# Moving half of a modulation sum from token mixing into the FFN that needs it

## The chip, the cores and the metric

The kernel runs on one core of a Trainium2 chip. The metric is the device time of one execution in microseconds; the time before is the median of three runs.

## The reference

A trunk of two layers (DEPTH) works on x of 256 tokens by 1024 channels, float32. Each layer has three sub-layers: a SwiGLU FFN, a token mixing of three attentions in parallel, and a second SwiGLU FFN. Every sub-layer is wrapped in the same way, with shift, scale and gate that come from a vector c through a matrix ada_w of 1024 by 9216 per layer (three vectors of 1024 for each of three sub-layers):

```
c_act = silu(c)
mod = (c_act @ ada_w[l] + ada_b[l]).reshape(bsz, N_SUB, 3, D_MODEL)
h = rms_norm(x, ln_pre[i]) * (1 + scale) + shift
x = x + res_w * gate * rms_norm(fn(h), ln_post[i])
```

Mixing is one combined input projection, eight sliding-window heads with sinks, eight heads of compressed, selected and windowed attention, eight stick-breaking heads, three gated branch projections added up, and an output projection.

## The kernel before

All products of weights run on TensorE (PE) in float32r as three matmuls (high by high, low by high, high by low). So each unit of weights (128 partitions by 2048 columns, 1 MB) goes through a pipeline: SyncE (SP) loads it into one of three raw buffers, ScalarE (ACT) rounds it into a high half (`hi_parts`, L576), VectorE (DVE) subtracts for the low half (`lo_parts`, L862), and TensorE uses both. The order of the work on each engine is written out by hand, with semaphores between engines.

An FFN has 11 steps of 256 hidden channels, each with three units: two for gate and up, one for down. Mixing has 36 units and as many steps: 0 to 13 project to queries, keys and values, 14 to 31 are branches (three units each: two of merge gate, one of branch), 32 to 35 the output projection. At step p VectorE makes the low half of unit p + 4 (AHEAD). Some of mixing's steps (JOB_STEPS: 5 to 8, 11 to 21, 23, 24, 26) also carry attention jobs, two per step: scores on TensorE, row maxima on VectorE, exponentials on ScalarE, scaling, a transpose through PSUM, a copy by ScalarE (L707), and the product with the values. The stick-breaking jobs (steps 19 to 26) have products on VectorE (L1098 to L1102), sums by TensorE (L1537 to L1539), a mask on VectorE (`mask`, L1118) and an exponential. A pair of heads ends with a high half by ScalarE (L714) and a low half by VectorE (L1126), and in VectorE's order a step begins with that low half, then the masks, later the low half of the weights, and last, where there is one, a modulation sum. TensorE waits ahead of units 22 and 25 until the masks of four and of eight stick-breaking jobs are done, since a branch product takes a PSUM bank that they read.

The modulation product c_act @ ada_w isn't done by TensorE's units. SP loads rows of ada_w, and VectorE multiplies each with its c_act and adds (`ada_sum` in the FFNs, L1035 and L1039; in mixing L1335 and L1338); TensorE then adds over the partitions with a matrix of ones, eight column blocks for 1024 columns, 16 matmuls in the trace (`sum_cols`, L1372). Which columns are summed where:

- first FFN, steps 2 to 9: 4096 columns (mixing's three vectors and the second FFN's shift), 512 a step, eight instructions a step;
- mixing: 2048 columns (the second FFN's scale and gate), one block of 128 rows on each of eight steps, the table MIX_ADA of (buffer, step of SP's load, step of VectorE's sum). TensorE turns the scale into columns at the end of unit 29 and the gate at the opening of the second FFN;
- second FFN of layer 0, steps 2 to 9: 3072 columns (layer 1's first FFN), 384 a step. Layer 1's second FFN has none.

The gate is scaled on VectorE (`gate`), turned by TensorE (`gate_row`) and copied (`gate_turned`), on steps 3 and 4 of each FFN; it is needed at the FFN's end.

Of the kernel before, what the change touches and what calls it, by code (L numbers as in the profile page):

```python
# [47 lines left out]
WIDE = 64  # L48


ADA_COLS = (4 * D, 3 * D)
MIX_ADA = ((0, 16, 12), (0, 20, 15), (0, 23, 18), (1, 25, 20), (0, 26, 21), (1, 28, 23), (0, 29, 24), (1, 31, 26))


def mix_ada_at(column, v):
# [60 lines left out]
def trunk_program(nc, A, out):  # L116
    ctx = ExitStack()
    with ctx:
# [75 lines left out]


        job_z = [region(5120, 3 * P), cmp_p[:, 0:12, :].rearrange("p a b -> p (a b)")]
        mix_acc = region(1024, 2 * D)
        mix_acc_cols = region(0, 3 * D)
        mix_raw = [region(3072, 2 * D), region(5632, 2 * D)]
        w1 = region(0, 2, 16, P)  # L200
        mg = region(0, TOK, 512)
        hbuf = region(10240, KC, S)
# [122 lines left out]
        def mods_before(l, s):  # L325

            return l * 4 * NSUB + (3, 7, 11, 15)[s]
# [41 lines left out]

            return l * LAYER_UNITS + k  # L370

        def ada_width(f):

            return ADA_COLS[f] // ADA_STEPS

        def ada_view(f, half):

            w = ada_width(f)
            at = 2 * MOD + half * 4 * w
            return arena[:, at:at + 4 * w].rearrange("p (c n) -> p c n", n=w)  # L380

# [56 lines left out]
        def _(sp):  # L438
# [52 lines left out]
            def ffn(l, f):  # L491
                k0 = f * (FFN_UNITS + MIX_UNITS)
                start = l == 0 and f == 0
                def ada_load(j, half):
                    if f == 0 or l < DEPTH - 1:
                        ada_half_load(j, half)

                def ada_half_load(j, half):
                    w = ada_width(f)
                    lw, col = (l, MOD) if f == 0 else ((l + 1) % DEPTH, 0)  # L500

                    sp.wait_ge(ada_sums, ada_before(l, f, j) + 4 * half - 4 + SUMS_AHEAD)
                    sp.dma_start(ada_view(f, half),
                                 A["ada_w"][lw, 4 * P * half:4 * P * half + 4 * P, col + (j - 1) * w:col + j * w]
                                 .rearrange("(c p) n -> p c n", p=P)).then_inc(ada_half[half], 16)

                for q in range(3 if start else 0, FFN_UNITS):
                    load(l, k0 + q)
                    if start and 6 <= q < 10:
                        first_gate(q - 2)  # L510
                    if start and q == 11:
                        sp.wait_ge(gate_sums, 6)
                    if start and q == 12:
                        sp.wait_ge(gate_sums, 8)
                    if q >= 11 and q % 3 == 2:
                        ada_load((q - 8) // 3, 0)
                    if q >= 12 and q % 3 == 0:
                        ada_load((q - 9) // 3, 1)
                    if q == FFN_UNITS - 1:
                        ada_load(ADA_STEPS, 1)  # L520

            for l in range(DEPTH):
                ffn(l, 0)

                for v in range(MIX_UNITS):
                    load(l, FFN_UNITS + v)
                    if v == 6:
                        sp.wait_ge(cols_ps, l * 6 + 3)
                        for e in range(2):
                            rows = A["cmp_w1"][l, e].rearrange("(c p) h -> p c h", p=P)  # L530
                            for half in range(2):
                                cs = slice(8 * half, 8 * half + 8)
                                sp.dma_start(w1[:, e, cs], rows[:, cs]).then_inc(w1_in, 16)  # L533
                        for e in range(2):
                            sp.dma_start(w2k[:, e, :], A["cmp_w2"][l, 0]).then_inc(w1_in, 16)
                        sp.dma_start(g_raw[:, :, :], A["w_in"][l, :, GATE_COL:GATE_COL + 24].rearrange("(c p) n -> p c n", p=P)).then_inc(bg_in, 16)
                        sp.wait_ge(h_ps, (l * NSUB + 1) * 4 + 4)
                        sp.dma_start(w2v, A["cmp_w2"][l, 1]).then_inc(w1_in, 16)
                    k = mix_ada_at(1, v)
                    if k is not None:  # L540
                        b = MIX_ADA[k][0]
                        if mix_ada_turn(k):
                            last = max(i for i in range(k) if MIX_ADA[i][0] == b)
                            sp.wait_ge(mix_sums, l * KC + last + 1)
                        else:

                            sp.wait_ge(sc_done, l * NJ + (8, 24)[b])
                        sp.dma_start(mix_raw[b], A["ada_w"][l, k * P:k * P + P, 2 * MOD + D:3 * MOD]).then_inc(mix_ada[b], 16)
                ffn(l, 1)
            for t in range(TOK):  # L550
                sp.wait_ge(x_done, DEPTH * NSUB * TOK + t + 1)
# [299 lines left out]
        def _(dve):  # L851
# [125 lines left out]
            def ffn(l, f):  # L977
# [32 lines left out]
                def loop_step(j):  # L1010

                    def sums(pair):
                        if j < ADA_FIRST and l == 0 and f == 0:
                            gate_sum(4 * j + pair)
                        if (j, pair) == (3, 0):
                            dve.wait_ge(cols_ps, l * 6 + 1 + 4 * f)
                            gate(l, 2 * f, 2 * KC)
                        if (j, pair) == (4, 0):
                            gate_turned(2 * f, l * 3 + 1 + 2 * f)
                        if 0 <= j - ADA_FIRST < ADA_STEPS and (f == 0 or l < DEPTH - 1):  # L1020
                            ada_sum(j - ADA_FIRST + 1, pair)
                    step(j, lambda i: lo_parts(l, k0 + 3 * j + AHEAD + i), sums)

                def ada_sum(j, pair):

                    w = ada_width(f)
                    acc = ada_acc[:, (j - 1) * w:j * w]
                    half = pair // 2
                    src = ada_view(f, half)
                    if pair % 2 == 0:  # L1030
                        dve.wait_ge(ada_half[half], ((l * 2 + f) * ADA_STEPS + j) * 16)
                    for c in (2 * (pair % 2), 2 * (pair % 2) + 1):
# [17 lines left out]
                def modulation(i):  # L1050
# [9 lines left out]
                        gate_copy(l, 2)  # L1060
                    if i == 3 and l < DEPTH - 1:
                        dve.wait_ge(cols_ps, l * 6 + 6)
                        shift(l + 1, 0, 0)
                        gain(l + 1, 0, KC)

                step(FSTEPS - 1, next_units, modulation)

# [287 lines left out]
        def _(pe):  # L1355
# [47 lines left out]
            def ffn(l, f):  # L1403
# [48 lines left out]
                first = l == 0 and f == 0  # L1452
                if not first:
                    h_columns(l, 2 * f, 0)
                if f == 1:
                    sum_cols(mix_acc_cols, 2 * KC, KC, mods_before(l, 2))
                elif l:
                    sum_cols(ada_acc, 2 * KC, KC, mods_before(l, 0))
                gate_up(k0, 0, 0, 0, first=True)
                gate_up(k0 + 1, 1, 0, 0, first=True, between=None if first else lambda: h_columns(l, 2 * f, 1))  # L1460
                gate_up(k0, 0, 0, 1, first=True)
# [1 line left out]
                for j in range(1, FSTEPS):  # L1463
# [3 lines left out]
                    if first and j == 3:  # L1467
                        pe.wait_ge(gate_sums, KC)
                        sum_cols(ada_acc, 2 * KC, KC, 0)
                    if j == 4:  # L1470
                        gate_row(2 * f, l * 3 + 1 + 2 * f)
                    for t in range(TOK):
                        gate_up(k0 + 3 * j, 1, j, t)
# [7 lines left out]
                    sum_cols(ada_acc, 0, 2 * KC, mods_before(l, 0) + 1)  # L1481
                elif l < DEPTH - 1:
                    pe.wait_ge(ada_sums, ada_before(l + 1, 0, 1) + SUMS_AHEAD)
                    sum_cols(ada_acc, 0, 2 * KC, mods_before(l, 2) + 1)
                gate_rows_out(l, 2 * f)
                down(k0 + FFN_UNITS - 1, FSTEPS - 1, 0)
                down(k0 + FFN_UNITS - 2, FSTEPS - 2, 1)
# [384 lines left out]
```

## Time and profile before

| | |
|---|---|
| median of 3 runs | 1439.09 us (1438.53 to 1440.38) |
| profiled execution | 1436.26 us, span 1434.5 us |
| TensorE matmul busy | 1362.8 us, 95% |
| VectorE busy | 1002.8 us, 70% |
| ScalarE busy | 696.1 us, 49% |
| mean granted TensorE clock | 0.982 |
| read from HBM | 298 MB, 208 GB/s over the span |

The span runs from the first to the last instruction of the profiled execution, whose own time is a little longer. Matmuls are pipelined, so their durations overlap: back to back, one of 512 columns follows the other after 0.23 us though each is listed with 0.39. The granted clock is a share of 2.4 GHz; 0.50 is 1.2 GHz.

### The profile page before, as it was taken

How to read it: one execution, taken by the hardware profiler on the slowest of the kernel's cores; microseconds unless marked ns; L12 is line 12 of the kernel's file. 1: busy time of each engine (PE TensorE's matmuls, PEld its weight loads, DVE VectorE, ACT ScalarE, POOL GpSimd, SP SyncE). 2: the span in 40 equal slices, each digit the busy share in tenths (PEclk: the TensorE clock that was granted, in tenths of full speed). 3: DMA queues.
4: the chain of work that ended last, by engine and by line, in shares of the span. 5: the costliest groups of instructions: out<-in, count | busy, mean ns of one | idle time of the engine just before them, and what ended most of it. 6: DMA issues, size and time to landing. Idle time of an engine off the chain costs nothing.

```text
span 1434.5 us, 18690 instructions
## 1 busy us (share of the span) xinstructions
PE 1362.8 (95%) x7413; PEld 1145.1 (80%) x7413; DVE 1002.8 (70%) x1459; ACT 696.1 (49%) x997; POOL 1.2 (0%) x9
## 2 busy tenths in 40 slices
PE   2799999999999999999999999999999999999998
PEld 2688888989777787888888888899887778788886
DVE  5777886586887757677766787666788876654543
ACT  2534435554666447343465434374455654644442
POOL 0000000000000000000000000000000000000000
PEclk9799999999999999999999999999999999999999
DMA  9998984744455553888828899647335555275550
GB/s 335 332 325 295 312 303 146 211 121 145 148 190 192 177 176 123 288 286 272 275 77 284 305 318 309 220 120 210 132 107 174 195 186 177 85 239 194 187 176 30
DMA packets 207815, 300.30 MB, mean 209 GB/s; under 512 B 11847, under 2 KB 153935, under 8 KB 205680
## 3 DMA queue, kind: packets, MB, share of 16 engines
q1 hardware_dynamic: 204760, 296.49, 62.1%
q10 hardware_dynamic: 2968, 2.62, 0.6%
q8 instruction: 59, 0.97, 0.3%
q14 instruction: 28, 0.23, 0.0%
HBM read 298.00 MB, written 1.07 MB: 208 GB/s over the span
## 4 chain that ended last, share of the span: by engine, by line
PE 66%; DVE 15%; ACT 10%; issue 5%; DMA 3%; SPq 2%; DVEq 0%; ACTq 0%
PE ps L1359 20%; PE ps L1361 20%; PE ps L1360 20%; DVE w_lo L862 4%; ACT w_hi L576 4%; PE ps L1372 1%; DMA arena<-in_ada_w 1%; PE ps L1434 1%; ACT arena L694 1%; DVE arena L1338 1%; DMA w_raw<-in_w_in 1%; SPq L533 1%; PE ps L1753 1%; PE ps L1399 1%; DVE x L946 1%
## 5 line engine op out<-in xcount | busy, mean ns | idle before, releaser
L862 DVE TENSOR_TENSOR w_lo<-w_raw,w_hi 128x2048 fp32r<-128x2048 f32 x204 | 466.5, 2289 | 178.7 <-ACT w_hi L576 177.5
L576 ACT ACTIVATE w_hi<-w_raw 128x2048 fp32r<-128x2048 f32 x204 | 389.5, 1910 | 195.6 <-PE ps L1361 156.7
L1359 PE MATMUL ps<-w_hi,h_hi 128*128 128x512 f32 (+2 forms) x1056 | 407.0, 385 | 6.7 <-DVE h_lo L914 6.1
L1361 PE MATMUL ps<-w_hi,h_lo 128*128 128x512 f32 (+2 forms) x1056 | 399.7, 379 | 0.0
L1360 PE MATMUL ps<-w_lo,h_hi 128*128 128x512 f32 (+2 forms) x1056 | 399.3, 378 | 0.0
L1359 PEld LDWEIGHTS ps<-w_hi,h_hi 128*128 128x128 f32 x1056 | 200.0, 189 | 44.7 <-issue 6.3
L1361 PEld LDWEIGHTS ps<-w_hi,h_lo 128*128 128x128 f32 x1056 | 199.9, 189 | 37.7
L1360 PEld LDWEIGHTS ps<-w_lo,h_hi 128*128 128x128 f32 x1056 | 200.3, 190 | 34.5
L1359 PE MATMUL ps<-w_hi,act_hi 128*128 128x512 f32 x480 | 191.6, 399 | 9.1 <-DVE arena L1118 9.1
L1360 PE MATMUL ps<-w_lo,act_hi 128*128 128x512 f32 x480 | 190.0, 396 | 0.0
L1361 PE MATMUL ps<-w_hi,act_lo 128*128 128x512 f32 x480 | 189.9, 396 | 0.0
L1039 DVE SCALAR_TENSOR_TENSOR arena<-arena,c_act 128x512 f32<-128x512 f32 (+1 forms) x168 | 118.3, 704 | 3.4
L1359 PEld LDWEIGHTS ps<-w_hi,act_hi 128*128 128x128 f32 x480 | 92.0, 192 | 29.3 <-issue 10.0
L1361 PEld LDWEIGHTS ps<-w_hi,act_lo 128*128 128x128 f32 x480 | 91.9, 191 | 19.6
L1360 PEld LDWEIGHTS ps<-w_lo,act_hi 128*128 128x128 f32 x480 | 92.2, 192 | 19.0
L663 ACT ACTIVATE act_hi<-ps 128x512 fp32r<-128x512 f32 x44 | 26.3, 597 | 147.4 <-PE ps L1434 147.4
L1359 PE MATMUL ps<-h_hi,w_hi 128*128 128x256 f32 x336 | 97.2, 289 | 0.0
L1360 PE MATMUL ps<-h_lo,w_hi 128*128 128x256 f32 x336 | 95.5, 284 | 0.0
L1361 PE MATMUL ps<-h_hi,w_lo 128*128 128x256 f32 x336 | 95.3, 284 | 0.0
L992 DVE TENSOR_TENSOR act_lo<-ps,act_hi 128x512 fp32r<-128x512 f32 x44 | 30.4, 690 | 82.2 <-ACT act_hi L663 82.2
L657 ACT ACTIVATE arena<-ps 128x256 f32<-128x256 f32 x88 | 33.8, 384 | 105.4 <-PE ps L1361 105.3
L1359 PEld LDWEIGHTS ps<-h_hi,w_hi 128*128 128x128 f32 x336 | 65.0, 193 | 0.3
(201 smaller groups left out, 1309.9 us busy)
## 6 DMA issues: line engine op xcount, KB each, us to landing
w_raw<-in_w_in SPq DMA_DIRECT2D x104, 512.0 KB, 4.7
arena<-in_ada_w SPq DMA_DIRECT2D x48, 1024.0 KB, 7.3
w_raw<-in_ffn_w_gate SPq DMA_DIRECT2D x88, 512.0 KB, 4.0
w_raw<-in_ffn_w_up SPq DMA_DIRECT2D x88, 512.0 KB, 5.1
w_raw<-in_ffn_w_down SPq DMA_DIRECT2D x88, 512.0 KB, 4.6
arena<-in_ada_w SPq DMA_DIRECT2D x24, 512.0 KB, 6.6
w_raw<-in_w_branch SPq DMA_DIRECT2D x24, 512.0 KB, 4.7
arena<-in_ada_w SPq DMA_DIRECT2D x16, 768.0 KB, 6.6
```

The lines of the kernel that those rows point to most:

```text
L533: sp.dma_start(w1[:, e, cs], rows[:, cs]).then_inc(w1_in, 16)
L576: act.activation(w_hi[:, u % RING, :], w_raw[:, u % RAW, :], ACT.Copy).then_inc(hi_ready, 1)
L657: act.activation(ffn_s[:, t, :], ps[:, GU + t, 0:FB], ACT.Silu).then_inc(silu_done, 1)
L663: act.activation(act_hi[:, 0, 2 * (j % 2):2 * (j % 2) + 2, :], ps[:, TB, :].rearrange("p (a b) -> p a b", b=S), ACT.Copy).then_inc(ahi_rea ...
L694: act.activation(job_p[:, b, P:3 * P], job_s[:, b, P:3 * P], ACT.Exp, bias=st[:, 3:4], accum_out=st[:, 5:6]).then_inc(front_done, 1)
L862: dve.tensor_tensor(w_lo[:, u % RING, :], w_raw[:, u % RAW, :], w_hi[:, u % RING, :].bitcast(F32), ALU.subtract).then_inc(lo_ready, 1)
L946: dve.scalar_tensor_tensor(out=x[:, t, :], in0=xs[:, t, :], scalar=stat[:, 4 + t:5 + t], in1=x[:, t, :], op0=ALU.mult, op1=ALU.add).then_i ...
L992: dve.tensor_tensor(act_lo[:, 0, 2 * (j % 2):2 * (j % 2) + 2, :], ps[:, TB, :].rearrange("p (a b) -> p a b", b=S), act_hi[:, 0, 2 * (j % 2 ...
L1039: ins = dve.scalar_tensor_tensor(out=acc, in0=src[:, c], scalar=c_act[:, k:k + 1], in1=acc, op0=ALU.mult, op1=ALU.add)
L1359: pe.matmul(out_, lh, rh, start=first, stop=False, skip_group_check=True)
L1360: pe.matmul(out_, lh, rl, start=False, stop=False, skip_group_check=True)
L1361: return pe.matmul(out_, ll, rh, start=False, stop=last, skip_group_check=True)
```

## The change

The second FFN's gate is no longer summed in mixing but on the second FFN's own steps 2 and 3, in both layers. In layer 0 the 3072 columns for layer 1 follow on steps 4 to 9. All sums in FFNs are of 512 columns. Mixing sums only the scale, 1024 columns, in one eighth of the rows on each of steps 12, 14, 16, 18, 22, 25, 27 and 28, where it had 2048 columns on 12, 15, 18, 20, 21, 23, 24 and 26. TensorE turns the gate's sums into columns on step 5 of the second FFN and no longer at its opening; the gate is scaled and turned three and four steps later there. The total read from ada_w stays as it is.

```diff
-ADA_COLS = (4 * D, 3 * D)
-MIX_ADA = ((0, 16, 12), (0, 20, 15), (0, 23, 18), (1, 25, 20), (0, 26, 21), (1, 28, 23), (0, 29, 24), (1, 31, 26))
+ADA_WIDTH = D // 2
+ADA_GATE = D // ADA_WIDTH
+MIX_ADA = ((0, 16, 12), (1, 17, 14), (0, 20, 16), (1, 22, 18), (0, 24, 22), (1, 26, 25), (0, 30, 27), (1, 33, 28))
...
-        mix_acc = region(1024, 2 * D)
-        mix_acc_cols = region(0, 3 * D)
-        mix_raw = [region(3072, 2 * D), region(5632, 2 * D)]
+        mix_acc = region(1024, D)
+        mix_acc_cols = region(0, 2 * D)
+        mix_raw = [region(3072, D), region(4096, D)]
...
+        def ada_steps(l, f):
+
+            return ADA_GATE if l == DEPTH - 1 and f == 1 else ADA_STEPS
+
+        def ada_source(l, f, j):
+
+            c0 = (j - 1) * ADA_WIDTH
+            if f == 0:
+                return l, MOD + c0
+            return (l, 2 * MOD + 2 * D + c0) if c0 < D else (l + 1, c0 - D)
...
-                    if f == 0 or l < DEPTH - 1:
+                    if j <= ada_steps(l, f):
                         ada_half_load(j, half)
...
-                            sp.wait_ge(sc_done, l * NJ + (8, 24)[b])
-                        sp.dma_start(mix_raw[b], A["ada_w"][l, k * P:k * P + P, 2 * MOD + D:3 * MOD]).then_inc(mix_ada[b], 16)
+                            sp.wait_ge(sc_done, l * NJ + HEADS)
+                        sp.dma_start(mix_raw[b], A["ada_w"][l, k * P:k * P + P, 2 * MOD + D:2 * MOD + 2 * D]).then_inc(mix_ada[b], 16)
...
-                        if (j, pair) == (3, 0):
+                        if (j, pair) == (3 + 3 * f, 0):
                             dve.wait_ge(cols_ps, l * 6 + 1 + 4 * f)
-                            gate(l, 2 * f, 2 * KC)
-                        if (j, pair) == (4, 0):
+                            gate(l, 2 * f, 0 if f else 2 * KC + KC * l)
+                        if (j, pair) == (4 + 4 * f, 0):
                             gate_turned(2 * f, l * 3 + 1 + 2 * f)
-                        if 0 <= j - ADA_FIRST < ADA_STEPS and (f == 0 or l < DEPTH - 1):
+                        if 0 <= j - ADA_FIRST < ada_steps(l, f):
                             ada_sum(j - ADA_FIRST + 1, pair)
...
-                if f == 1:
-                    sum_cols(mix_acc_cols, 2 * KC, KC, mods_before(l, 2))
-                elif l:
-                    sum_cols(ada_acc, 2 * KC, KC, mods_before(l, 0))
+                if f == 0 and l:
+                    sum_cols(ada_acc, 3 * KC, KC, mods_before(l, 0))
...
+                    if f == 1 and j == 5:
+                        pe.wait_ge(ada_sums, ada_before(l, 1, 1 + ADA_GATE) + SUMS_AHEAD)
+                        sum_cols(ada_acc, 0, KC, mods_before(l, 2))
-                    if j == 4:
+                    if j == 4 + 3 * f:
                         gate_row(2 * f, l * 3 + 1 + 2 * f)
```

## Rows read from the trace of the kernel before

**Rows 1.** The page's busy time, share of the span and instructions of each engine

```profile
PE 1362.8 (95%) x7413; PEld 1145.1 (80%) x7413; DVE 1002.8 (70%) x1459; ACT 696.1 (49%) x997; POOL 1.2 (0%) x9
```

**Rows 2.** Busy us (count) of each engine in FFN 1, layer 0; then clock, DMA

```profile
70.00:220.00 150.00, 150.00 (x687) 124.50 (x686) 119.67 (x122) 59.99 (x53) 0.00 (x0) 1.00 0.91 311
```

**Rows 3.** TensorE's waits: who for whom, us in total, times, longest

```profile
PE ps L1543 <- ACT arena L707: 9.7, 12, 1.8
...
PE ps L1359 <- DVE arena L1118: 9.1, 4, 2.5
```

**Rows 4.** TensorE's timeline, steps 16 to 18: start, us, instruction, idle ahead

```profile
400.51 0.65 PE L1564 MATMUL ps<-arena 128*64 128x256 f32 x4 [0.44 <-ACT arena L707]
...
403.77 0.52 PE L1543 MATMUL ps<-ident,arena 128*128 128x128 f32 x3 [1.04 <-ACT arena L707]
...
412.91 0.52 PE L1543 MATMUL ps<-ident,arena 128*128 128x128 f32 x3 [0.42 <-ACT arena L707]
```

**Rows 5.** TensorE's timeline, the first matmul of units 22 and 25

```profile
443.56 0.47 PE L1359 MATMUL ps<-w_hi,act_hi 128*128 128x512 f32 x1 [2.07 <-DVE arena L1118]
...
471.87 0.66 PE L1359 MATMUL ps<-w_hi,act_hi 128*128 128x512 f32 x1 [2.47 <-DVE arena L1118]
```

**Rows 6.** Stretches with busy us and granted clock behind these waits, and earlier

```profile
444.00:449.00 5.00, 5.00 (x17) 3.92 (x16) 2.73 (x3) 4.50 (x7) 0.00 (x0) 0.66 0.00 0
...
472.00:477.00 5.00, 5.00 (x16) 3.92 (x17) 3.35 (x2) 3.31 (x3) 0.00 (x0) 0.66 0.01 0
...
400.00:404.00 4.00, 2.52 (x22) 1.75 (x22) 2.76 (x11) 3.62 (x8) 0.00 (x0) 1.00 0.00 0
```

**Rows 7.** VectorE's timeline, sums L1338 of steps 20, 23 and what follows

```profile
439.80 2.35 DVE L1338 SCALAR_TENSOR_TENSOR arena<-arena,c_act 128x2048 f32<-128x2048 f32 x1
...
442.07 0.41 DVE L1126 TENSOR_TENSOR act_lo<-ps,act_hi 128x256 fp32r<-128x256 f32 x1
...
468.12 2.34 DVE L1338 SCALAR_TENSOR_TENSOR arena<-arena,c_act 128x2048 f32<-128x2048 f32 x1
...
470.38 0.41 DVE L1126 TENSOR_TENSOR act_lo<-ps,act_hi 128x256 fp32r<-128x256 f32 x1
```

**Rows 8.** ScalarE's timeline, the high halves of the pairs' outputs

```profile
440.36 0.36 ACT L714 ACTIVATE act_hi<-ps 128x256 fp32r<-128x256 f32 x1
...
468.67 0.37 ACT L714 ACTIVATE act_hi<-ps 128x256 fp32r<-128x256 f32 x1
```

**Rows 9.** VectorE's groups by form: shapes, count, busy us, mean ns

```profile
L1039 DVE SCALAR_TENSOR_TENSOR arena<-arena,c_act 128x512 f32<-128x512 f32 x112 | 83.8, 748 | 2.3
...
L1039 DVE SCALAR_TENSOR_TENSOR arena<-arena,c_act 128x384 f32<-128x384 f32 x56 | 34.5, 615 | 1.1
...
L1338 DVE SCALAR_TENSOR_TENSOR arena<-arena,c_act 128x2048 f32<-128x2048 f32 x14 | 32.8, 2345 | 0.0
...
L1162 DVE SCALAR_TENSOR_TENSOR arena<-arena,c_act 128x1024 f32<-128x1024 f32 x14 | 18.0, 1284 | 4.3 <-DMA arena<-in_ada_w 3.4
```

**Rows 10.** TensorE's timeline, end of unit 29

```profile
501.86 1.89 PE L1372 MATMUL ps<-ones,arena 128*128 128x64 f32 x16
```

**Rows 11.** VectorE's timeline, low halves of units 30, 31 and 32

```profile
487.72 2.29 DVE L862 TENSOR_TENSOR w_lo<-w_raw,w_hi 128x2048 fp32r<-128x2048 f32 x1 [1.38 <-ACT w_hi L576]
...
493.60 2.29 DVE L862 TENSOR_TENSOR w_lo<-w_raw,w_hi 128x2048 fp32r<-128x2048 f32 x1 [1.33 <-ACT w_hi L576]
...
498.63 2.29 DVE L862 TENSOR_TENSOR w_lo<-w_raw,w_hi 128x2048 fp32r<-128x2048 f32 x1
```

**Rows 12.** DMA issues: count, KB each, median us from issue to landing

```profile
arena<-in_ada_w SPq DMA_DIRECT2D x24, 512.0 KB, 6.6
```

**Rows 13.** The chain in order of time, inside layer 0's first FFN

```profile
101.44 1.73 PE ps L1372 x16
```

**Rows 14.** All engines' timeline, opening of layer 0's second FFN

```profile
545.03 0.42 DVE L914 TENSOR_TENSOR h_lo<-arena,h_hi 128x256 fp32r<-128x256 f32 x1 [0.17 <-ACT h_hi L619]
...
545.60 0.47 PE L1359 MATMUL ps<-w_hi,h_hi 128*128 128x512 f32 x1
```

More of the change, by code:

```diff
@@ L370, in unit_of, with ada_view @@
             return l * LAYER_UNITS + k
[L372 to L378, printed above, removed]
+        def ada_steps(l, f):
[5 more added lines that the diff above has]
+            return (l, 2 * MOD + 2 * D + c0) if c0 < D else (l + 1, c0 - D)
+        def ada_view(half):
+            w = ADA_WIDTH
             at = 2 * MOD + half * 4 * w
@@ L494, in ada_load @@
                 def ada_load(j, half):
-                    if f == 0 or l < DEPTH - 1:
+                    if j <= ada_steps(l, f):
                         ada_half_load(j, half)
                 def ada_half_load(j, half):
-                    w = ada_width(f)
-                    lw, col = (l, MOD) if f == 0 else ((l + 1) % DEPTH, 0)
+                    lw, col = ada_source(l, f, j)
                     sp.wait_ge(ada_sums, ada_before(l, f, j) + 4 * half - 4 + SUMS_AHEAD)
-                    sp.dma_start(ada_view(f, half),
-                                 A["ada_w"][lw, 4 * P * half:4 * P * half + 4 * P, col + (j - 1) * w:col + j * w]
+                    sp.dma_start(ada_view(half),
+                                 A["ada_w"][lw, 4 * P * half:4 * P * half + 4 * P, col:col + ADA_WIDTH]
                                  .rearrange("(c p) n -> p c n", p=P)).then_inc(ada_half[half], 16)
@@ L1024, in ada_sum @@
                 def ada_sum(j, pair):
-                    w = ada_width(f)
-                    acc = ada_acc[:, (j - 1) * w:j * w]
+                    acc = ada_acc[:, (j - 1) * ADA_WIDTH:j * ADA_WIDTH]
                     half = pair // 2
-                    src = ada_view(f, half)
+                    src = ada_view(half)
                     if pair % 2 == 0:
@@ L1062, in modulation @@
                         dve.wait_ge(cols_ps, l * 6 + 6)
-                        shift(l + 1, 0, 0)
-                        gain(l + 1, 0, KC)
+                        shift(l + 1, 0, KC)
+                        gain(l + 1, 0, 2 * KC)
                 step(FSTEPS - 1, next_units, modulation)
@@ L1483, in ffn @@
                     pe.wait_ge(ada_sums, ada_before(l + 1, 0, 1) + SUMS_AHEAD)
-                    sum_cols(ada_acc, 0, 2 * KC, mods_before(l, 2) + 1)
+                    sum_cols(ada_acc, KC, 2 * KC, mods_before(l, 2) + 1)
                 gate_rows_out(l, 2 * f)
```

## The prediction

> **What bounds the kernel now.** The page comes first: TensorE (PE) is busy 95% of the span [rows 1], so time can come only from what it idles, from the speed at which it runs, or from work taken off it. The chain of waits confirms it for the FFNs: there the chain is one matmul after the other, and TensorE is busy 150 of 150 us while VectorE (DVE) has about 30 us to spare [rows 2]. The list of TensorE's waits comes next. Two of its entries lie in mixing: 9.7 us behind ScalarE's (ACT's) copies of the jobs (L707), and 9.1 us, in only four waits, behind VectorE's masks of the stick-breaking jobs (L1118) [rows 3]. Layer 0's timeline places them: three small idles of steps 16 to 18, 1.9 us together [rows 4], and two large ones, 2.07 us ahead of unit 22 and 2.47 us ahead of unit 25 [rows 5]. The four waits, 9.1 us, are twice these two: layer 1 repeats them, so I work out one layer and double it.
>
> Each large idle is followed by a slow stretch: over 444 to 449 us and over 472 to 477 us the granted clock averages 0.66, which is some 3.4 us at 1.2 instead of 2.4 GHz; 5.0 x 0.34 = 1.7 us are lost each time. The 1.5 us of idle inside 400 to 404 us are not followed by one, and the clock there is 1.00 [rows 6].
>
> **Mixing, the wait at unit 22.** VectorE's step 20 ends with a sum of 2048 columns at 439.80, and the next instruction, the low half of a pair's output (L1126), starts at 442.07, without idle before it [rows 7]. Its input, ScalarE's L714, was ready at 440.36 + 0.36 = 440.72 [rows 8]. So the sum ends last there. With no sum on step 20, L1126 and the two masks behind it can start 1.35 us earlier; then ScalarE is late next, and TensorE still idles some 0.7 us. Gain 1.35; bounds 0 (something else holds the masks) and the whole 2.07.
>
> **The wait at unit 25.** The same picture: sum of step 23 at 468.12, L1126 at 470.38, L714 ready at 468.67 + 0.37 = 469.04 [rows 7, 8]: 1.34 us. Against it stands the new sum on step 22, which lies ahead of the masks of step 23 and so of the loop mask, exponential, high half, low half that feeds step 24. It costs between nothing (the sum of 2.35 us on step 21 goes, so VectorE comes early) and its own 1.2 us. I take 0.45, nearer to nothing for that reason: net gain 0.9, bounds 0 and 2.47.
>
> **Steps 12 to 18.** A sum of 1024 columns holds VectorE for 1.28 us by the setup's sums of that size, 1.2 from start to start; one of 2048 2.35, or 2.26 from start to start [rows 9]. The first, which only multiplies, falls from 1.2 to 0.7 (estimate, halved beside its fixed part). VectorE then stands, against before, at -0.5 after step 12, +0.7 after step 14 and -1.6 after step 15. That removes the 0.44 + 1.04 us of idle which followed step 15's sum. But step 16 now adds 1.2, so step 17 begins only 0.4 us earlier, and TensorE, 1.5 us ahead, idles some 1.1 us more at step 18's copies, where it had idled 0.42 [rows 4]. 0.4 us stay. Step 18's sum is 1.07 shorter, which takes another 0.25 from the small waits behind it (estimate). Gain 0.65; bounds a loss of 1.2 (step 16's sum wholly on the path) and a gain of 1.9, all the idle of [rows 4].
>
> **The slow stretches.** If the idles at units 22 and 25 shrink to about 0.7 and 1.2 us, below the 2.07 that was followed by half speed, both stretches go: 2 x 1.7 = 3.4 us per layer. Bounds 0 and 3.4. Unit 25 is the less sure: 0.7 and 0.4 us of idle stand shortly ahead of it.
>
> **The end of mixing.** TensorE needs all eight sums at the end of unit 29, where it turns them into columns, at 501.86 [rows 10]. The eighth moves from step 26 to step 28, the seventh from 24 to 27, both into VectorE's run from low half 31 (493.60) through four merges to low half 32, which starts at 498.63 [rows 11] and ends near 500.9. That leaves 0.95 us of slack; two sums add 2.4; TensorE waits 1.4 us. Bounds 0 and 1.5. Queued behind the wait is unit 30, so the whole array stands; on VectorE the scale and low half 33 come as much later. The transfer for the last sum is issued behind unit 33's weights, which wait for low half 30, done near 490: with 1.4 us of issue and the 6.6 us that a transfer of 512 KB into this area took [rows 12] it lands at 498, 2.9 us before it is wanted. The other transfers have longer, and the sums that free their buffers are done before SP comes to them, so nothing behind them in SP's queue is held.
>
> **The FFNs.** Eight columns' sums (16 matmuls L1372) took 1.73 us on the chain where they stand inside an FFN's loop [rows 13]. They now stand in the second FFN's step 5, where nothing idles: +1.73 per layer. At that FFN's opening they were free: its first matmul starts at 545.60, while VectorE's first low quarter of h starts at 545.03 and takes 0.42 [rows 14]; removing them there gives 0.1 (bounds 0 and 1.73). Net +1.65.
>
> The VectorE sums of the second FFN grow from 384 to 512 columns in layer 0: 0.748 - 0.615 = 0.13 us each [rows 9], 64 of them, some 8 us. In layer 1, 16 of 0.75 are new, some 11 us with the shorter first ones. I cost them at nothing: the first FFN carries eight sums of 512 on every one of these steps, with the same loads, and TensorE idles nowhere in it [rows 2]. The cover is about 30 us in 150, or 3 us a step; beyond it each us would count. The gate's scaling and turning on steps 6 to 8 keeps its distance to what TensorE asks for.
>
> One rule speaks against the change. Where a sum costs 2.35 us at 2048 columns and 1.28 at 1024 [rows 9], halving it saves less than half; over the kernel mixing loses about 16 us of VectorE time and the FFNs gain about 19. The Trainium skill (VectorE: DVE Perf Modes, section on the fixed extra latency of SBUF sources) says the same of all such instructions, that a fixed cost is paid per instruction, and so advises fewer and larger ones. By that rule the kernel would be 3 us slower; by the rows the added time lies where VectorE has spare time. It is the fourth rival.
>
> **New idles and the clock.** The 1.4 us ahead of the columns at unit 29, and the FFN's opening, where 0.7 us of idle, the transposes and now about 1.6 us of idle follow each other, are new. I count one slow stretch from them in the two layers: +0.85 per layer; bounds 0 and 3.4. The Trainium skill (TensorE: Matmul & The Clock Gate, What's actually happening) says that the gate's watch runs freely and does not start with the kernel, so that the same idle can meet it differently from run to run.
>
> **Sum.** Per layer -1.35 - 0.9 - 0.65 - 3.4 + 1.4 + 1.65 + 0.85 = -2.4; twice, -4.8 us. The profiled execution took 1436.26 us (span 1434.5 and 1.8 around it), so 1431.5 of its kind; the median of the runs is 2.8 us above it, which gives 1434.3, 0.33% less. Without the clock the sum would be +0.15 per layer: work moved costs what the shorter waits give. The forecast is one about the slow stretches.
>
> **Rivals.**
> - All four old slow stretches go and no new one comes: 2 x (-2.4 - 0.85) = -6.5, 1432.6 us. For it: idles of 1.5 us at 400 us cost no clock [rows 6]. Against: four new places.
> - The clock gives nothing back on balance (unit 25's stretches stay, or new ones replace the old): 0 to 1 of four returned, +0.3 to -1.4, so 1437.7 to 1439.4. For it: unit 25 keeps three idles close together.
> - Slower: the masks at units 22 and 25 are not freed, because ScalarE's L714 comes as much later as the sum is gone. The point from which it decides is 1.3 us; short of it the gain shrinks in proportion. Then neither idle nor clock comes back, and -0.65 + 1.4 + 1.65 = +2.4 per layer: 1443.9 us. Against it: L714 follows ScalarE's own work, which nothing here lengthens [rows 8].
> - Slower by VectorE's total: the second FFN's steps become VectorE's, +3 us or more at 1442. Against it: [rows 2].
>
> **How the numbers follow.** The forecast 0.46 (own range 1433.5 to 1436.0: two or three stretches returned on balance), all clear 0.12, clock returns nothing 0.28, masks not freed 0.10, VectorE's total 0.04. A measurement tells about 0.2%, 2.9 us, from no change: faster 0.58, same 0.28, slower 0.14. The range reaches from beyond the all-clear case, with 0.8 us more a layer from steps 12 to 18, 1431.0, to the end of the third case, 1439.6.
>
> **What would show it.** No idle above 1 us ahead of unit 22 and about 1.2 ahead of unit 25 (step right), about 2 at either (wrong); the granted clock 1.00 in the 5 us behind both; about 1.4 us of wait on VectorE's sum ahead of the columns at unit 29; 16 column matmuls in the second FFN's step 5, 1.73 us, and a first matmul of that FFN that starts no earlier against its h; no TensorE wait on low halves in the second FFN. The forecast is wrong if the clock still falls behind units 22 or 25, if it falls in new places more than once, or if idles of steps 14 to 18 grow beyond 2 us.

## The result and the profile after

The changed kernel took 1430.92 us in the median (1430.23 to 1433.77, five runs) against 1439.23 for the kernel before in the same comparison (1438.53 to 1441.12, five runs): ratio 0.9941, interval 0.9927 to 0.9956. The forecast was 1434.3 with a range from 1431.0, so the direction was right and the median lies 0.08 us below the range. The profiled execution took 1430.92 us (span 1429.1) where that of before took 1436.26 (span 1434.5): 5.3 us less, where the forecast, made against that execution, had 4.8. The median fell by 8.3.

The page's busy times, after; they answer to [rows 1]:

```profile
PE 1355.6 (95%) x7413; PEld 1139.4 (80%) x7413; DVE 1005.9 (70%) x1475; ACT 695.6 (49%) x997; POOL 1.2 (0%) x9
```

TensorE is busy 7.2 us less with the same 7413 matmuls: they ran faster, at a mean granted clock of 0.987 in place of 0.982. VectorE has 3.1 us more work in 16 more instructions.

TensorE's waits after (who for whom, us in total, times, longest) answer to [rows 3]. The lines of the code have moved by six or seven: L1550 is L1543 of before and L714 its L707; L1365 is L1359, L1124 is L1118, L921 is L914.

```profile
PE ps L1550 <- ACT arena L714: 11.6, 12, 1.8
...
PE ps L1365 <- DVE h_lo L921: 9.6, 8, 2.4
...
PE ps L1365 <- DVE arena L1124: 3.8, 4, 1.2
...
PE ps L1378 <- DVE arena L1344: 2.4, 2, 1.2
```

The masks' wait fell from 9.1 to 3.8 us, four times as before. A new entry, 2.4 in two waits, is the sum ahead of unit 29's columns. The wait for h at the FFNs' openings was 6.1 in six waits in the kernel before and is 9.6 in eight: the gate's columns no longer fill it.

TensorE's timeline after (start, us, instruction, idle ahead): the first matmuls of units 22 and 25 in layer 0, where [rows 5] have 2.07 and 2.47.

```profile
444.05 0.47 PE L1365 MATMUL ps<-w_hi,act_hi 128*128 128x512 f32 x1 [0.74 <-DVE arena L1124]
...
469.70 0.47 PE L1365 MATMUL ps<-w_hi,act_hi 128*128 128x512 f32 x1 [1.17 <-DVE arena L1124]
```

Layer 1 has 0.74 and 1.16. The windows behind the two (stretch, length, busy us and count of PE, PEld, DVE, ACT, POOL, then granted clock, DMA share, GB/s), where [rows 6] show a clock of 0.66:

```profile
444.80:449.80 5.00, 5.00 (x23) 4.13 (x22) 3.29 (x4) 3.90 (x6) 0.00 (x0) 1.00 0.00 0
471.00:476.00 5.00, 5.00 (x24) 4.14 (x23) 4.15 (x4) 2.66 (x4) 0.00 (x0) 1.00 0.16 34
```

In these 5 us TensorE got through 23 and 24 matmuls. The five microseconds behind layer 1's two units are at 1.00 as well.

VectorE's timeline after, the low half of a pair on steps 20 and 23 (L1126 of before, [rows 7]):

```profile
442.25 0.42 DVE L1132 TENSOR_TENSOR act_lo<-ps,act_hi 128x256 fp32r<-128x256 f32 x1 [0.87 <-ACT act_hi L721]
...
468.20 0.42 DVE L1132 TENSOR_TENSOR act_lo<-ps,act_hi 128x256 fp32r<-128x256 f32 x1 [0.87 <-ACT act_hi L721]
```

In the kernel before VectorE came to it late, straight from the sum. Now it stands 0.87 us waiting for ScalarE's high half: ScalarE is what is late next, as the forecast said, and it did not come later by as much as the sum was gone.

The copies of steps 16 to 18 on TensorE, where [rows 4] have 0.44, 1.04 and 0.42:

```profile
404.89 0.52 PE L1550 MATMUL ps<-ident,arena 128*128 128x128 f32 x3 [0.44 <-ACT arena L714]
415.24 0.52 PE L1550 MATMUL ps<-ident,arena 128*128 128x128 f32 x3 [1.64 <-ACT arena L714]
```

Two waits in place of three, 2.08 us in place of 1.90; layer 1 has one of 1.64 where it had 1.90. Here the forecast had a gain. The whole entry for the copies rose by 1.0 us, though (9.7 + 0.9 to 11.6), and most of that stands earlier, ahead of mixing's first sum, where the change moves nothing: layer 0 has a wait of 0.89 us, and one of 0.33 at 362, where the kernel before has a single one of 0.34 behind a fall of the clock. After, then before (wait, and window around it):

```profile
353.39 0.52 PE L1550 MATMUL ps<-ident,arena 128*128 128x128 f32 x3 [0.89 <-ACT arena L714]
```

```profile
350.68 0.88 PE L1543 MATMUL ps<-ident,arena 128*128 128x128 f32 x3 [0.34 <-ACT arena L707]
```

```profile
348.00:353.00 5.00, 4.66 (x32) 3.83 (x29) 4.29 (x21) 1.06 (x3) 0.00 (x0) 0.66 0.11 41
```

The two go together in every trace of this case, in both layers: where the clock falls just ahead of these copies (at about 350 or 1042 us), the first of them waits 0.2 to 0.4 us, and where it does not fall, 0.9, with another 0.3 behind it. A fall there costs less than its 1.7 us, since the waits take part of it back.

VectorE ahead of unit 29's columns, answering to [rows 11]:

```profile
495.86 2.28 DVE L869 TENSOR_TENSOR w_lo<-w_raw,w_hi 128x2048 fp32r<-128x2048 f32 x1
498.06 1.28 DVE L1344 SCALAR_TENSOR_TENSOR arena<-arena,c_act 128x1024 f32<-128x1024 f32 x1
```

Then TensorE there (answering to [rows 10]), at the second FFN's opening ([rows 14]) and on that FFN's step 5:

```profile
499.40 2.00 PE L1378 MATMUL ps<-ones,arena 128*128 128x64 f32 x16 [1.18 <-DVE arena L1344]
...
541.67 0.47 PE L1365 MATMUL ps<-w_hi,h_hi 128*128 128x512 f32 x1 [1.72 <-DVE h_lo L921]
...
627.68 1.90 PE L1378 MATMUL ps<-ones,arena 128*128 128x64 f32 x16
```

The 16 column matmuls stand in step 5 with no idle ahead. The opening now idles 1.72 us. Finally the second FFN's inside, after:

```profile
560.00:720.00 160.00, 160.00 (x736) 132.74 (x734) 121.81 (x125) 66.96 (x60) 0.00 (x0) 1.00 0.89 301
```

VectorE has 121.8 us of work there (116.6 in the same window of the kernel before) and TensorE is busy 160 of 160: no low half is late.

### The profile page after: what moved, and what is told of

Its sections match the earlier page's. It is cut to its first block, busy times and chain, and to the rows that moved or that the text cites. A ratio compares the mean times of both kernels' runs of the same rounds, so it can differ in the third digit from the quotient of the medians.

```text
span 1429.1 us, 18714 instructions
## 1 busy us (share of the span) xinstructions
PE 1355.6 (95%) x7413; PEld 1139.4 (80%) x7413; DVE 1005.9 (70%) x1475; ACT 695.6 (49%) x997; POOL 1.2 (0%) x9
## 4 chain that ended last, share of the span: by engine, by line
PE 67%; DVE 12%; ACT 10%; issue 5%; DMA 3%; SPq 2%; ACTq 0%; DVEq 0%
PE ps L1365 20%; PE ps L1367 20%; PE ps L1366 20%; ACT w_hi L583 4%; DVE w_lo L869 4%; PE ps L1378 2%; DMA arena<-in_ada_w 1%; PE ps L1440 1%; ACT arena L701 1%; DMA w_raw<-in_w_in 1%; SPq L540 1%; PE ps L1760 1%; PE ps L1405 1%; DVE arena L1344 1%; DVE x L953 1%
## 5 line engine op out<-in xcount | busy, mean ns | idle before, releaser
L583 ACT ACTIVATE w_hi<-w_raw 128x2048 fp32r<-128x2048 f32 x204 | 389.5, 1910 | 188.8 <-PE ps L1367 151.3
L1365 PE MATMUL ps<-w_hi,h_hi 128*128 128x512 f32 (+2 forms) x1056 | 405.9, 384 | 9.6 <-DVE h_lo L921 9.6
L1365 PEld LDWEIGHTS ps<-w_hi,h_hi 128*128 128x128 f32 x1056 | 199.5, 189 | 47.5 <-issue 10.2
L1365 PE MATMUL ps<-w_hi,act_hi 128*128 128x512 f32 x480 | 190.2, 396 | 3.8 <-DVE arena L1124 3.8
L1045 DVE SCALAR_TENSOR_TENSOR arena<-arena,c_act 128x512 f32<-128x512 f32 x182 | 136.3, 749 | 3.7
L1365 PEld LDWEIGHTS ps<-w_hi,act_hi 128*128 128x128 f32 x480 | 91.2, 190 | 23.7 <-issue 4.7
L1365 PE MATMUL ps<-h_hi,w_hi 128*128 128x256 f32 x336 | 96.9, 288 | 0.0
L1365 PEld LDWEIGHTS ps<-h_hi,w_hi 128*128 128x128 f32 x336 | 64.7, 193 | 0.3
```

The lines of the kernel that those rows point to most:

```text
L583: act.activation(w_hi[:, u % RING, :], w_raw[:, u % RAW, :], ACT.Copy).then_inc(hi_ready, 1)
L1045: ins = dve.scalar_tensor_tensor(out=acc, in0=src[:, c], scalar=c_act[:, k:k + 1], in1=acc, op0=ALU.mult, op1=ALU.add)
L1365: pe.matmul(out_, lh, rh, start=first, stop=False, skip_group_check=True)
```

## The experiments

Two theories stood at the start. The first: the halved sums shorten the idles at units 22 and 25, and the clock, which no longer falls behind them, gives most of the gain. The rival: the new places of the sums do it. A third question came with the result: why the median fell 3 us further than the profiled executions did.

**The kernel before again**, no edit.

> The kernel before, once more, for the question why the medians lie 8.3 us apart and the two profiled executions only 5.3. Theory 1 (luck of the clock): the first profile of before had fewer slow stretches than its ordinary runs. Then a second trace shows the same four waits ahead of units 22 and 25 (9.1 us in all) with a slow stretch behind each, but one or two more stretches elsewhere, behind the gate rows at the FFNs' ends above all, and an execution nearer to 1439 than to 1436. Theory 2 (the waits differ from run to run): the same number of stretches, nine, and other waits.

1438.27 us in the median (1436.20 to 1441.40, 11 runs), ratio 0.9991 (0.9981 to 1.0001). The profiled execution took 1436.20, its masks' waits are 9.1 us in four, and the clock fell behind all four units. At 1436 again, it can't settle why ordinary executions take longer; the last two traces of this section do more.

**The changed kernel again**, no edit.

> The changed kernel, once more. Theory 1: the idles ahead of units 22 and 25 are again 0.7 and 1.2 us with no slow stretch behind them, the wait ahead of unit 29's columns is again 1.2 us, and the slow stretches elsewhere come in other places than in the first trace, three to six of them; 1430 to 1434 us. Theory 2: the stretches come in the same places (235 and 727 us) and the time moves with the waits.

1430.98 us (1429.67 to 1431.53, five runs), ratio 0.9938 (0.9926 to 0.9951); the profiled execution took 1429.67. Masks' waits 3.8, wait ahead of unit 29's columns 2.4, and again no fall behind the four units. Falls elsewhere stand at 235, 726 and 924; in the first trace they are at 236, at 727 (twice as long) and at 1042. What follows: these idles and waits belong to the kernels, not to one execution.

**Halved sums on the old steps.**

```diff
-MIX_ADA = ((0, 16, 12), (1, 17, 14), (0, 20, 16), (1, 22, 18), (0, 24, 22), (1, 26, 25), (0, 30, 27), (1, 33, 28))
+MIX_ADA = ((0, 16, 12), (1, 20, 15), (0, 23, 18), (1, 25, 20), (0, 26, 21), (1, 28, 23), (0, 29, 24), (1, 31, 26))
```

> The gate goes to the second FFN, but mixing's sums, 1024 columns now, stay on the old steps 12, 15, 18, 20, 21, 23, 24 and 26. Idles ahead of units 22 and 25 should fall by 1.07 us each, to 1.0 and 1.4; the wait ahead of unit 29's columns goes. Theory that shorter idles alone keep the clock: against before 4.3 us of idle, 6.8 us of clock and some 2 us at the copies of steps 16 to 19 gained, 3.3 us of columns in the second FFN paid: 9 to 10 us less than before, 1 to 2 us less than the changed kernel. Rival, that it takes the sums off the steps with stick-breaking jobs: the clock still falls at one or both waits, and the gain is 3 to 6 us.

1429.81 us (1426.95 to 1432.54, six runs), ratio 0.9930 (0.9917 to 0.9942). TensorE at units 22 and 25, and the windows behind them:

```profile
442.02 0.47 PE L1365 MATMUL ps<-w_hi,act_hi 128*128 128x512 f32 x1 [0.74 <-DVE arena L1124]
...
468.15 0.47 PE L1365 MATMUL ps<-w_hi,act_hi 128*128 128x512 f32 x1 [1.41 <-DVE arena L1124]
```

```profile
443.00:448.00 5.00, 5.00 (x23) 4.13 (x22) 3.29 (x4) 4.08 (x7) 0.00 (x0) 1.00 0.00 0
469.00:474.00 5.00, 5.00 (x24) 4.14 (x23) 4.07 (x3) 2.66 (x4) 0.00 (x0) 1.00 0.06 17
```

The whole gain is there with sums still on steps 20 and 23, and the wait at unit 29 is absent. So the halving brings it; the new steps add nothing that can be measured.

**Sums of 2048 columns on the new steps**, from the kernel before (the loads of SP moved where the buffers asked for it).

```diff
-MIX_ADA = ((0, 16, 12), (0, 20, 15), (0, 23, 18), (1, 25, 20), (0, 26, 21), (1, 28, 23), (0, 29, 24), (1, 31, 26))
+MIX_ADA = ((0, 16, 12), (0, 19, 14), (0, 21, 16), (0, 23, 18), (1, 25, 22), (0, 26, 25), (1, 30, 27), (0, 33, 28))
```

> The new steps alone: mixing sums 2048 columns on steps 12, 14, 16, 18, 22, 25, 27 and 28 (loads one to three steps ahead of them), the gate stays in mixing and its columns at the second FFN's opening. Theory: the clock stays up behind units 22 and 25 (6.8 us gained) and their idles shrink by 2 to 4 us in the two layers, but the two sums of 2.26 us in steps 27 and 28 make TensorE wait 3.5 us ahead of unit 29's columns in each layer (7 us), and steps 14 and 16 cost 1 to 3 us: about the time of before, 1436 to 1440. Rival, that the steps and not the size bring the gain: 6 us or more below before.

1454.43 us (1453.80 to 1455.17, four runs), ratio 1.0101 (1.0088 to 1.0114): far beyond both expectations. TensorE's timeline at step 24, unit 25 and the end of unit 29, then the windows behind:

```profile
470.81 0.70 PE L1537 MATMUL ps<-arena,neg_tri 128*128 128x256 f32 x2 [1.95 <-DVE arena L1102]
472.34 1.22 PE L1537 MATMUL ps<-arena,neg_tri 128*128 128x256 f32 x2 [0.38 <-DVE arena L1102]
...
475.15 0.76 PE L1359 MATMUL ps<-w_hi,act_hi 128*128 128x512 f32 x1 [0.74 <-DVE arena L1118]
...
508.74 2.95 PE L1372 MATMUL ps<-ones,arena 128*128 128x64 f32 x16 [3.32 <-DVE arena L1338]
```

```profile
471.00:477.00 6.00, 4.88 (x17) 3.79 (x17) 3.28 (x7) 4.96 (x9) 0.00 (x0) 0.59 0.84 332
509.00:515.00 6.00, 6.00 (x24) 5.24 (x24) 2.53 (x3) 0.00 (x0) 0.00 (x0) 0.55 0.26 102
```

The waits came as expected: the masks' sank to 3.0 us, and the wait ahead of unit 29's columns is 3.3 us a layer. What was not counted is the chain behind a sum of 2048 on step 22, which the prediction had named for the halved one: the masks behind it start at 463.06, ScalarE's exponential, for which that engine waits 3.61 us, at 463.64, the weights' high half at 465.01, their low half at 466.94, and only then come the products for which TensorE idles 1.95 us. And the clock falls behind that and behind unit 29's wait, in both layers. The new steps need the halved sums.

**VectorE kept busy at the end of steps 20 and 23**, four instructions of 512 columns into an unused region in the changed kernel, where the kernel before had its long sums.

```diff
+                    if p in (20, 23):
+                        for q in range(2):
+                            own.done(dve.tensor_scalar(out=region(2048 + 512 * q, 512), in0=region(2048 + 512 * q, 512),
+                                                       scalar1=c_act[:, 0:1], scalar2=None, op0=ALU.mult))
+                            own.done(dve.tensor_scalar(out=region(2048 + 512 * q, 512), in0=region(2048 + 512 * q, 512),
+                                                       scalar1=c_act[:, 0:1], scalar2=None, op0=ALU.mult))
```

> The changed kernel with four additional multiplications of 512 columns on VectorE, into a part of the arena that nothing reads, at the end of steps 20 and 23, where before had its sums. They hold VectorE some 2.1 us, of which 0.87 is idle now; so TensorE's idles ahead of units 22 and 25 should grow from 0.74 and 1.17 us to about 2.0 and 2.4, what they were before. Theory (most of the gain is the clock): slow stretches come back behind all four waits; 5 us of idle and 7 of clock, 11 to 13 us slower than the changed kernel. Rival (the path alone): no stretch comes back, 5 us slower.

1437.75 us (1434.59 to 1445.01, 12 runs), ratio 0.9992 (0.9978 to 1.0006): no difference from the kernel before is left. TensorE at units 22 and 25 of layer 0, and the windows behind both units in both layers:

```profile
442.28 0.47 PE L1371 MATMUL ps<-w_hi,act_hi 128*128 128x512 f32 x1 [1.56 <-DVE arena L1124]
...
469.37 0.76 PE L1371 MATMUL ps<-w_hi,act_hi 128*128 128x512 f32 x1 [2.30 <-DVE arena L1124]
```

```profile
443.00:448.00 5.00, 5.00 (x23) 4.14 (x23) 3.00 (x3) 4.22 (x7) 0.00 (x0) 1.00 0.00 0
470.00:475.00 5.00, 5.00 (x19) 4.03 (x18) 3.47 (x3) 2.81 (x3) 0.00 (x0) 0.76 0.11 8
1136.00:1141.00 5.00, 5.00 (x24) 4.10 (x23) 2.73 (x3) 4.49 (x7) 0.00 (x0) 1.00 0.01 3
1163.00:1168.00 5.00, 5.00 (x13) 3.84 (x13) 2.29 (x1) 3.07 (x3) 0.00 (x0) 0.50 0.10 9
```

The masks' waits rose from 3.8 to 7.7 us, and the clock fell behind unit 25 (2.30 us of idle) in both layers and not behind unit 22 (1.56). In layer 0 that fall costs 1.7 us; in layer 1 it lasts twice as long, 6.8 us from 1161.9, and costs 3.4. With 3.9 us of idle that makes 9.0. The profiled execution rose by 7.7, as other falls differ too, and the median by 6.8 over the changed kernel's. That lies between the two expectations, 11 to 13 us with falls behind all four units and 5 with none. This is the mechanism put back by itself, in part, and most of the gain goes with it.

**The columns of step 5 formed twice.** The second set repeats the first.

```diff
                         pe.wait_ge(ada_sums, ada_before(l, 1, 1 + ADA_GATE) + SUMS_AHEAD)
+                        sum_cols(ada_acc, 0, KC, mods_before(l, 2), last=False)
                         sum_cols(ada_acc, 0, KC, mods_before(l, 2))
```

> The changed kernel with the gate's columns on step 5 of the second FFN formed twice, 32 matmuls with the matrix of ones in place of 16. If that step has nothing to hide them behind, as the forecast's term of +1.73 us per layer says, 3.5 us slower than the changed kernel and the row of them doubled; rival, that TensorE would have waited there anyway: no difference.

1436.42 us (1432.12 to 1440.16, 11 runs), ratio 0.9976 (0.9964 to 0.9988). The second FFN's columns in its trace:

```profile
628.87 3.68 PE L1378 MATMUL ps<-ones,arena 128*128 128x64 f32 x32
```

3.68 against 1.90 us, and from the opening of the second FFN to its gate rows 188.8 us against 187.0 (layer 1: 185.3 against 183.4): the columns cost 1.8 us where they stand, as expected. The median rose by 5.5, though, and the other 1.8 us are not explained by it. The trace has 1.2 us more of wait for VectorE's copies (L1232) in layer 1's mixing, and a fall of the clock at 1194, behind the wait ahead of unit 29's columns; but other falls come and go too (the one at 235 is twice as long, those at 727 and 1042 are gone).

**Three other sets of steps** for the halved sums, to take the wait at unit 29 away. The first also loads two steps earlier.

```diff
-MIX_ADA = ((0, 16, 12), (1, 17, 14), (0, 20, 16), (1, 22, 18), (0, 24, 22), (1, 26, 25), (0, 30, 27), (1, 33, 28))
+MIX_ADA = ((0, 14, 10), (1, 16, 12), (0, 18, 14), (1, 20, 16), (0, 22, 18), (1, 26, 22), (0, 29, 25), (1, 31, 26))
```

> The changed kernel with mixing's sums on steps 10, 12, 14, 16, 18, 22, 25 and 26. The wait of 1.2 us ahead of unit 29's columns goes in both layers; step 10, which has no job, takes the first sum for nothing. If the other waits stay: 2 to 3 us less than the changed kernel, about 1428 us. Rival: a sum on step 12 that now adds instead of only multiplying, and one more step with a sum among the jobs, give it back.

1431.65 us (1429.03 to 1434.49, six runs), ratio 0.9944 (0.9929 to 0.9959): the wait at unit 29 is gone, but the time did not move. The copies took part of it back:

```profile
PE ps L1550 <- ACT arena L714: 14.0, 15, 1.8
```

At steps 16 to 18 TensorE waits 2.41 us in each layer, where the two traces of the changed kernel have 2.08 (1.64 in one layer of the four): 0.7 to 1.1 us for both layers, of the 2.4 gained at unit 29. The rest stays open.

The second set has no sums on steps 14 and 16.

```diff
+MIX_ADA = ((0, 14, 10), (1, 16, 12), (0, 19, 15), (1, 22, 18), (0, 24, 21), (1, 27, 24), (0, 29, 25), (1, 31, 26))
```

> The changed kernel with mixing's sums on steps 10, 12, 15, 18, 21, 24, 25 and 26: none on 20, 22 and 23, none on 14 and 16, none on 27 and 28. Wait ahead of unit 22 0.5 to 0.8 us, ahead of unit 25 1.0 or less, none ahead of unit 29's columns, less at the copies of steps 16 to 18 than in the changed kernel. 4 to 6 us less than the changed kernel and 1 to 3 less than the halved sums on the old steps: 1425 to 1428 us. Rival: the clock falls behind more of the FFNs' gate rows, and the two can't be told apart.

1428.42 us (1427.62 to 1429.87, five runs), ratio 0.9925 (0.9911 to 0.9938); 0.4 above what was expected; copies 11.7, no wait at unit 29. The third:

```diff
+MIX_ADA = ((0, 16, 12), (1, 20, 15), (0, 22, 18), (1, 24, 21), (0, 27, 24), (1, 29, 25), (0, 31, 26), (1, 32, 27))
```

> The changed kernel with mixing's sums of 1024 columns on steps 12, 15, 18, 21, 24, 25, 26 and 27: none ahead of the masks of steps 20 and 23, none on the steps 14, 16 and 10, and one fewer behind low half 31. If the idles of the changed kernel come from where its sums stand, units 22 and 25 keep 0.74 and about 1.2 us, the wait ahead of unit 29's columns falls from 1.2 to about 0.2 us, and the copies of steps 14 to 18 take 1 to 2 us less than in the changed kernel, so 1427 to 1429 us. If the wait only moves to the copies, as with the earlier steps, 1430 to 1432 us.

1428.15 us (1424.81 to 1429.51, six runs), ratio 0.9914 (0.9899 to 0.9930). Its waits:

```profile
PE ps L1550 <- ACT arena L714: 9.2, 12, 1.8
...
PE ps L1365 <- DVE arena L1124: 3.8, 4, 1.2
```

The wait at unit 29 is gone and the copies wait 2.4 us less. Five kernels now have halved sums, and what TensorE waits at the copies of steps 16 to 18 of a layer follows their steps: 0.4 or 0.9 us with sums on 12, 15 and 18 (the old steps and the third set), 1.2 with a further one on 10 (the second set), 1.6 or 2.1 with 14 and 16 in place of 15 (the changed kernel), 2.4 with both (the first). The last two sets beat both kernels: the slowest of these eleven runs, 1429.87, is below nine of the changed kernel's ten. Between the two no difference can be told.

**The kernel before, two more traces**, no edit.

> The kernel before, for its trace alone. The question is why its ordinary executions take 2 to 4 us more than its two profiled ones. If it is the clock, a longer execution shows the same waits (9.1 us, four times, at the masks of units 22 and 25) and more or longer slow stretches than the other two profiles, some 1.7 us for each; if it is something else, the waits differ and the stretches do not. A profile at 1436 again leaves it open.

> As the one ahead of it: the kernel before once more, for its trace alone. Waits of 9.1 us in both; where the time is above 1437, the clock's theory wants the slow stretches to account for it, and the other theory wants a wait that is not in the profiles at 1436.

1438.39 and 1438.72 us. The first's wait at the masks, and its windows behind the four units and near the end:

```profile
PE ps L1359 <- DVE arena L1118: 9.1, 4, 2.5
```

```profile
445.00:450.00 5.00, 5.00 (x16) 3.92 (x16) 3.23 (x3) 3.98 (x6) 0.00 (x0) 0.66 0.00 0
472.00:477.00 5.00, 4.63 (x13) 3.74 (x14) 3.08 (x3) 3.81 (x4) 0.00 (x0) 0.66 0.00 0
1137.00:1142.00 5.00, 4.94 (x15) 3.97 (x16) 2.23 (x2) 4.91 (x9) 0.00 (x0) 0.66 0.01 3
1165.00:1170.00 5.00, 4.63 (x14) 3.72 (x15) 3.08 (x3) 3.81 (x4) 0.00 (x0) 0.66 0.02 3
1420.00:1426.00 6.00, 6.00 (x20) 4.77 (x21) 2.60 (x3) 1.66 (x5) 0.00 (x0) 0.72 0.00 0
```

The second has the same 9.1 us and 0.66 behind all four units. So the clock falls at these four places in all four traces of the kernel before, and at none of them in the two of the changed one. The first is 2.1 us longer than the trace of the forecast: TensorE is 0.4 us later from 233 us on, and a fall at 1421, which that trace does not have, costs 6 x 0.28 = 1.7. The second is 0.5 us later at 233 us and, with a fall at 236, 2.1 later at 246; none of that comes back behind it. The clock's theory asked for more slow stretches in the longer executions, and they are there. Behind the gate rows that end each FFN and each mixing the clock fell three times in each trace at 1436 us (530, 926 and 1223; 530, 731 and 1223) and four times in each at 1438 (530, 732, 1223 and 1421; 236, 532, 928 and 1225).

## Why the prediction missed, step by step

Both layers together, in us; the measured column compares the two profiled executions. The kernel before had nine slow stretches between the opening and the last gate rows (349, 445, 472, 530, 926, 1042, 1138, 1165 and 1223 us), the changed one the length of four (236, 727, which counts twice, and 1042); each costs 1.7. The one behind TensorE's last matmul, in both, is not counted.

| step | forecast | measured | from |
|---|---|---|---|
| masks, units 22 and 25 | -4.5 | -5.3 | 9.1 to 3.8 |
| copies of mixing's jobs | -1.3 | +1.0 | 9.7 + 0.9 to 11.6; steps 16 to 18 alone 3.8 to 3.7 |
| wait ahead of unit 29's columns | +2.8 | +2.4 | new |
| columns moved into the FFN | +3.3 | +3.5 | openings 6.1 to 9.6 |
| slow stretches, old and new | -5.1 | -8.5 | nine to four, 1.7 each |
| opening of the kernel | 0 | +0.9 | the first FFN's gate rows at 233.0 and at 233.9 |
| sum | -4.8 | -6.0 | |

The spans differ by 5.4. The other 0.6 stays open; a stretch in which TensorE is idle for a part, as the one at 349, costs less than 1.7. That -4.8 came so near to -5.4 is luck in part: the slow stretches gave 3.4 us more than forecast, and the copies and the opening, which differs between executions of the same kernel too (232.8 to 233.5 in four traces of before), took 3.2 back.

- **Units 22 and 25**: right in place and cause. Forecast were 0.7 and 1.2 us left; 0.74 and 1.17 came. By that the sum on step 22 cost next to nothing, where I gave it 0.45.
- **Steps 12 to 18**: wrong. The gain of 0.65 a layer did not come: 1.90 us of idle became 2.08 in layer 0 and 1.64 in layer 1 (2.08 in both in the second trace). At step 18's copies came 1.64 us of idle where I had about 1.5 (0.42 + 1.1); of the 1.48 us ahead of it, which I had going away, 0.44 stayed in three of four places; and step 18's shorter sum gave nothing that can be seen. By the other sets, sums on 14 and 16 in place of 15 cost some 1.2 us a layer. The rest of the +1.0 in the table is the wait ahead of mixing's first sum, which goes with the fall at 349.
- **Unit 29, the columns, the second FFN's VectorE**: right within 0.4 us each. The rule that speaks against the change, fewer and larger instructions (the Trainium skill, VectorE: DVE Perf Modes, on the fixed extra latency of SBUF sources), is seen in the profile's page, 3.1 us more VectorE time in 16 more instructions. It is not seen in the kernel's time, since the added work lies where TensorE is busy 160 of 160 us.
- **The clock**: the direction held. All four old stretches went, as forecast (-6.8). The one new stretch that I counted behind unit 29's wait and the FFN's opening (+1.7) came in neither trace of the changed kernel. The stretch at 349 went as well (-1.7), which no term had. Behind the gate rows the length of three came as before, at other places.
- **The steps that failed** are two. One is the term of the slow stretches, -5.1 by forecast and -8.5 by the traces: "I count one slow stretch from them in the two layers" did not come, and one more old one went. The other put the forecast out of its range, and it is the last: "the median of the runs is 2.8 us above it, which gives 1434.3". The sum said 1431.5 for a profiled execution, and the profiled one took 1430.92. But the 2.8 us were no property that the changed kernel shares. Over 61 runs the kernel before took 1436.20 to 1442.95, median 1439.24; the execution from which I read sits at the low edge of that, with one run below it. The changed kernel's ten runs lie between 1429.67 and 1433.77, and its two traced ones at 1430.92 and 1429.67, beside its median. Four traces of the kernel before, 1436.20 to 1438.72, average 1437.4, so against two of the changed one (1430.3) the fall is 7.1 and not 5.3.
- **Signs of being wrong** that the prediction named: the clock did not fall behind units 22 or 25. But it fell in two places where the trace before has no fall, 236 and 727 (the kernel before falls at 236 and at 731 in other traces), and layer 0's idles of steps 16 to 18, 2.08 us, passed the limit of 2.

How much of that spread is the clock? In part, as far as the traces go. The two longer traces have the same masks' waits as the two shorter ones and one more fall behind gate rows, 1.7 us of the 2.1 to 2.5 between them. The mean granted clock of a run shows it only roughly: the 24 runs of the kernel before with 0.982 or less have a median of 1440.8 us, the other 37 of 1438.3, but the first trace has 0.982 too, and took 1436.26. The mean also counts the opening, where the clock was at 0.50 for 17 or 20 us in most traces. In the two traces without that (the columns formed twice and the second set, 1.00 from 30 to 56 us) the first FFN's gate rows stand at 233.5 us, as against 232.8 to 233.9 in the six of the kernel before and the changed one, so it cost nothing that can be measured. Some 1.2 us of the 8.3 (8.3 less 7.1) stand in no trace; their cause stays open, as an execution without a profile can't be looked into.

The rivals: masks not freed and VectorE's total both fell by the rows above. "Clock returns nothing" fell. "All clear" had 1432.6, with the same 2.8 us on top; it is nearest to what came, though falls remain elsewhere (727 to 734 in the changed kernel's trace). The range ends at 1439.6, though the third case, from which it is taken, ends at 1439.4.

## What to carry to other kernels

Before a sum made against one profiled execution is carried to a median, see where that execution lies among the runs; where it is at their edge, give both ends of the offset, here 0 and 2.8 us, and not one. And count every slow stretch of a trace, not only those that a change is meant to remove: their number behind the gate rows differed by one between executions of the same kernel, which is 1.7 us. A shorter instruction on the engine that feeds TensorE can be worth more than its own time: halving eight sums on their old steps took 4.8 us of the masks' waits away and with them four slow stretches of 1.7 us, while the new steps without halving lost 14 us. Steps should be chosen after the size, by which waits are next: here the copies of steps 16 to 18 and the columns at unit 29, for another 2.8 us.

## What the runs showed of the hardware

- TensorE fell to half speed (granted clock 0.50, so 1.2 of 2.4 GHz) behind idles of 1.95 us at step 24, of 2.07, 2.30 and 2.47 us at units 22 and 25 and of 3.32 us at unit 29, in every trace that had them. With halved sums it kept full speed behind 0.74, 1.17, 1.41 and 1.56 us at units 22 and 25, behind 1.64 at step 18 and behind 1.72 at the second FFN's opening. An idle of 1.78 us at about 325 and 1016 us, which every trace has in both layers, was followed by a fall in 2 of 26 places.
- A short idle does not rule a fall out. Behind the gate rows, where no idle above 1.2 us stands near, the clock fell three or four times an execution in the four traces of the kernel before, and in one trace it fell behind the 1.18 us ahead of unit 29's columns. The Trainium skill (TensorE: Matmul & The Clock Gate, What's actually happening) has a watch that runs freely, so that the same idle can meet it differently. The traces agree for these falls, which stand at 236, 727 and 1042 in one trace of the changed kernel and at 235, 726 and 924 in the other; the longer idles of the four units were followed by a fall each time.
- The kernel with fewer such falls also varies less: ten runs over 4.1 us, against 61 over 6.8 us. With so different counts this is a hint only.
